# Reordering the S5 input, the gate projections and spatial mixing in a TensorE-bound block

### What is the reference?

```python
xn = rmsnorm(x, norm_gain)                                  # 1024 wide
u, v, z_a, x_b, z_b, g_a, g_b = split(xn @ w_in)            # 1024,1024,1024,512,512,1024,1024
v   = layernorm(gelu(v))
mix = w_s[h] (lower triangle) @ v, per chunk of 128 positions and head, + bias     # spatial mixing
y_a = (gelu(u) * mix * silu(z_a)) @ w_a_down
h_t = Abar h_{t-1} + Bbar x_b ; y_b = Re(C h_t) + D x_b     # S5, complex state, 32 groups of 64
p, q = split(gelu(y_b) @ w_glu)
y_b = (p * sigmoid(q) * silu(z_b)) @ w_b_down
out = rmsnorm(x + (sigmoid(g_a) * y_a + sigmoid(g_b) * y_b) @ w_out) * final_gain
```

### Which lines change?

The tile buffer `tgb` is new: the first four gate-B tiles go there, so they need not wait until the A projection has read gate-A. In steady tiles the S5 inputs go to banks 2 to 5 (`sb["b"]`), and the projections around them to 0, 1, 6 and 7. Two U tiles come before S5 input 1; S5 input 2 comes after four ZA tiles; all eight GA tiles come before spatial mixing; ZB and half of GB stand between its heads; one of the last two GB tiles moves into the middle of the B projection. The final norm of row block 2 moves behind the next tile's XB. The first tile gets gate-B tiles between the heads, and goes from three to two staging buffers at block 20 instead of 24. The weight order follows. The computation is the same.

```diff
--- before.py
+++ after.py
@@ -165,9 +165,9 @@
 BLK_AD, BLK_GLU, BLK_BD, BLK_WO = 24, 28, 32, 36
 NBLK = 40
 SEQ = ([BLK_XB, BLK_XB + 1] + list(range(BLK_V, BLK_V + 4)) + list(range(BLK_U, BLK_U + 4)) + list(range(BLK_ZA, BLK_ZA + 4))
-       + list(range(BLK_GA, BLK_GA + 4)) + [BLK_ZB, BLK_ZB + 1] + list(range(BLK_AD, BLK_AD + 4))
-       + [BLK_GB, BLK_GB + 1, BLK_GB + 2] + [BLK_GLU + 2, BLK_GLU, BLK_GLU + 3, BLK_GLU + 1] + [BLK_GB + 3]
-       + list(range(BLK_BD, BLK_BD + 4)) + list(range(BLK_WO, BLK_WO + 4)))
+       + list(range(BLK_GA, BLK_GA + 4)) + [BLK_ZB, BLK_ZB + 1] + [BLK_GB, BLK_GB + 1] + list(range(BLK_AD, BLK_AD + 4))
+       + [BLK_GB + 2] + [BLK_GLU + 2, BLK_GLU, BLK_GLU + 3, BLK_GLU + 1] + [BLK_BD, BLK_BD + 1, BLK_GB + 3]
+       + [BLK_BD + 2, BLK_BD + 3] + list(range(BLK_WO, BLK_WO + 4)))
 assert len(SEQ) == NBLK and sorted(SEQ) == list(range(NBLK))
 POS = {b: i for i, b in enumerate(SEQ)}
 SPK_A, SPK_B, SPK_C = 214, 512, 512
@@ -234,6 +234,9 @@
     b_szb = [Buf() for _ in range(4)]
     tga = P.sbuf("tga", [128, 8, ST], BF16)
     b_tga = [Buf() for _ in range(8)]
+    tgb = P.sbuf("tgb", [128, 4, ST], BF16)
+    b_tgb = [Buf() for _ in range(4)]
+    gbt = lambda ct: (tgb[:, ct, :], b_tgb[ct]) if ct < 4 else (tga[:, ct, :], b_tga[ct])
     hsh = P.sbuf("hsh", [128, 16, 2, NB], BF16)
     b_hsh = [Buf() for _ in range(4)]
     carry = P.sbuf("carry", [128, 2, 16], F32)
@@ -578,10 +581,10 @@
     b_stg = [[b_ring[6], b_ring[7]], [b_ring[8], b_ring[9]], [b_xin[2], b_xin[3]]]
     width = lambda gp: 1024 if BLK_GLU <= SEQ[gp % NBLK] < BLK_WO else 2048
     slot_of = lambda gp: gp % NR0 if gp < NBLK else (gp + NR0) % NR
-    stage_of = lambda gp: gp % 3 if gp < 24 else gp % 2
+    stage_of = lambda gp: gp % 3 if gp < 20 else gp % 2
 
     def stage_loads():
-        while ld["st"] < NBLK and ld["st"] < ld["next"] + (3 if ld["st"] < 24 else 2):
+        while ld["st"] < NBLK and ld["st"] < ld["next"] + (3 if ld["st"] < 20 else 2):
             gp = ld["st"]
             i, w = stage_of(gp), width(gp)
             op("sp", lambda e, gp=gp, i=i, w=w: e.dma_start(out=stg[i][:, 0:w], in_=wall[SEQ[gp], :, 0:w]), writes=b_stg[i], dma=True)
@@ -720,23 +723,27 @@
                                                                        rhs=ring[slot][:, o:o + 512], start=(k == 0), stop=(k == 7)),
                    reads=[b_ring[slot]] + sbufs(k), writes=[b_bank[pb + hf]])
 
+    sb = {"b": 0}
+
     def ws_group(Gs):
+        base = sb["b"]
         for G in Gs:
             for ri in range(2):
                 for j in range(L):
                     for s in range(4):
                         c0 = 256 * (G % 2) + NB * ri
                         op("pe", lambda e, G=G, s=s, ri=ri, j=j, c0=c0: e.matmul(
-                            bank(s)[:, c0:c0 + NB], lhsT=WS[32 * s:32 * s + 32, G, j, ri, :],
+                            bank(base + s)[:, c0:c0 + NB], lhsT=WS[32 * s:32 * s + 32, G, j, ri, :],
                             rhs=ub[32 * s:32 * s + 32, G, NB * j:NB * j + NB],
                             start=(j == 0), stop=(j == L - 1), tile_position=(32 * s, 0), skip_group_check=True),
-                           reads=[b_ub[G], b_ws], writes=[b_bank[s]])
+                           reads=[b_ub[G], b_ws], writes=[b_bank[base + s]])
 
     def s5_unit(G, hf):
         q0 = 4 * G + 2 * hf
         uc = 2 * G + hf
-        src = psA[:, 0:2048].rearrange("p (s g r c) -> p g r s c", s=4, g=2, r=2)[:, G % 2, :, 2 * hf:2 * hf + 2, :]
-        sb_bufs = [b_bank[2 * hf], b_bank[2 * hf + 1]]
+        base = sb["b"]
+        src = psA[:, 512 * base:512 * base + 2048].rearrange("p (s g r c) -> p g r s c", s=4, g=2, r=2)[:, G % 2, :, 2 * hf:2 * hf + 2, :]
+        sb_bufs = [b_bank[base + 2 * hf], b_bank[base + 2 * hf + 1]]
         bc4 = lambda a: a[:, q0:q0 + 2, 1:NB + 1].unsqueeze(1).to_broadcast([128, 2, 2, NB])
         sl4 = lambda i: s5t[i][:, :, :, 0:NB]
         Ta, bTa = sl4(hf), b_s5t[hf]
@@ -827,8 +834,9 @@
         elif kind == "zb":
             op("act", lambda e: e.activation(out=szb[:, ct, :], in_=bank(bk), func=AF.Silu), reads=[b_bank[bk]], writes=[b_szb[ct]])
         elif kind in ("ga", "gb"):
-            op("act", lambda e: e.activation(out=tga[:, ct, :], in_=bank(bk), func=AF.Tanh, scale=0.5),
-               reads=[b_bank[bk]], writes=[b_tga[ct]])
+            tg, b_tg = gbt(ct) if kind == "gb" else (tga[:, ct, :], b_tga[ct])
+            op("act", lambda e: e.activation(out=tg, in_=bank(bk), func=AF.Tanh, scale=0.5),
+               reads=[b_bank[bk]], writes=[b_tg])
 
     KIND = {"u": BLK_U, "za": BLK_ZA, "xb": BLK_XB, "zb": BLK_ZB, "ga": BLK_GA, "gb": BLK_GB}
 
@@ -866,6 +874,7 @@
         for ct in range(4):
             xtile("xb", ct, 4 + ct)
         if st > 0:
+            o_final(st - 1, 2)
             o_final(st - 1, 3)
         if st == 0:
             ld["cap"] = 5
@@ -885,32 +894,17 @@
         if st % SEQ_ST == 0:
             for uc in range(8):
                 op("pool", lambda e, uc=uc: e.memset(carry[:, :, 2 * uc:2 * uc + 2], 0.0), writes=[b_carry[uc]])
+        units = [(G, hf) for G in range(4) for hf in range(2)]
+        free = (6, 7, 0, 1)
+        sb["b"] = 2 if st > 0 else 0
         if st == 0:
             pm["g"] = itertools.chain(spatial_setup(), gw, w_outs(), gv)
-        if st > 0:
-            s5_first()
-            ws_group([0, 1])
-        units = [(0, 0), (0, 1), (1, 0), (1, 1)]
-        for ct in range(8):
-            xtile("u", ct, (4, 5, 4, 5, 6, 7, 4, 5)[ct])
-            if ct == 1:
-                v_norm(3)
-            if st > 0 and ct < 4:
-                s5_unit(*units[ct])
-            if st > 0 and nxt and ct >= 2 and ct < 6:
-                x_load(st + 1, ct - 2, True)
-        if st > 0:
-            ws_group([2, 3])
-        for ct in range(8):
-            xtile("za", ct, (6, 7, 4, 5)[ct % 4])
-            if ct % 2 == 1:
-                if st > 0:
-                    s5_unit(2 + ct // 4, ct // 2 % 2)
-                if st > 0 and nxt:
-                    stats_square(st + 1, ct // 2)
-        if st > 0 and nxt:
-            stats_finish(st + 1)
-        if st == 0:
+            for ct in range(8):
+                xtile("u", ct, (4, 5, 4, 5, 6, 7, 4, 5)[ct])
+                if ct == 1:
+                    v_norm(3)
+            for ct in range(8):
+                xtile("za", ct, (6, 7, 4, 5)[ct % 4])
             pump(1000)
             s5_first()
             ws_group([0, 1])
@@ -926,11 +920,32 @@
                 xtile("zb", ct, 4 + ct)
                 if ct < 2:
                     s5_unit(3, ct)
+        else:
+            s5_first()
+            for ct in range(8):
+                xtile("u", ct, (0, 1, 0, 1, 6, 7, 0, 1)[ct])
+                if ct == 1:
+                    v_norm(3)
+                    ws_group([0, 1])
+                    s5_unit(*units[0])
+                if ct > 1 and ct % 2 == 1:
+                    s5_unit(*units[ct // 2])
+                if nxt and ct >= 2 and ct < 6:
+                    x_load(st + 1, ct - 2, True)
+            for ct in range(8):
+                xtile("za", ct, free[ct % 4])
+                if ct == 3:
+                    ws_group([2, 3])
+                if ct >= 3 and ct < 7:
+                    s5_unit(*units[ct + 1])
+                if ct % 2 == 1 and nxt:
+                    stats_square(st + 1, ct // 2)
+            if nxt:
+                stats_finish(st + 1)
+            for ct in range(8):
+                xtile("ga", ct, free[ct % 4])
         for h in range(8):
-            bk = h % 4
-            if st > 0 and h == 0:
-                xtile("ga", 0, 6)
-                xtile("ga", 1, 7)
+            bk = sb["b"] + h % 4
             for C in range(4):
                 op("pe", lambda e, h=h, C=C, bk=bk: e.matmul(bank(bk)[:, 128 * C:128 * C + 128],
                                                             lhsT=vn[:, C, 128 * h:128 * h + 128],
@@ -943,16 +958,19 @@
                reads=[b_bank[bk], b_tb, b_lg], writes=[b_bank[bk]])
             op("dve", lambda e, h=h, bk=bk: e.tensor_tensor(out=gusz[:, h, :], in0=bank(bk), in1=gusz[:, h, :], op=ALU.mult),
                reads=[b_bank[bk], b_gusz[h]], writes=[b_gusz[h]])
-            if st > 0 and h < 6:
-                xtile("ga", h + 2, 4 + h % 4)
-        for ct in range(4 if st > 0 else 0):
-            xtile("zb", ct, 4 + ct)
+            if st > 0:
+                if h < 4:
+                    xtile("zb", h, free[h])
+                else:
+                    xtile("gb", h - 4, free[h - 4])
+            elif h % 2 == 1:
+                xtile("gb", h // 2, 4 + h // 2)
         if st > 0 and nxt:
             stats_bcast(st + 1)
             for k2 in range(4):
                 xt_load(st + 1, k2)
         for ct in range(8):
-            bk = ct % 4 + (4 if st == 0 else 0)
+            bk = sb["b"] + ct % 4
             proj(g0, BLK_AD, ct, 8, lambda k: gusz[:, k, :], lambda k: [b_gusz[k]], bk)
```

(21 more changed lines are left out.)

### What did one profiled run look like?

How to read it: one execution, slowest core, us unless ns; L and a number is a source line. 1 busy time by engine, 2 the same in 40 slices (tenths; PEclk the granted TensorE clock), 3 DMA queues, 4 the chain that set the end, 5 groups by cost and what they waited for, 6 DMA issues and landing times.

```text
span 2472.0 us, 44562 instructions; the slowest of 8 cores (2457.3 to 2472.0 us)
## 1 busy us (share of the span) xinstructions
PE 2236.6 (90%) x14190; PEld 1038.9 (42%) x14190; DVE 1406.3 (57%) x2565; ACT 816.9 (33%) x1190; POOL 811.1 (33%) x1349
## 2 busy tenths in 40 slices
PE   4488799999998999999899999989999998999997
PEld 1243244444444444444444444444444444444443
DVE  6672463656647365664736566473656647364663
ACT  4454242333324233232423323242333324233322
POOL 2241051422515142251514225151422516042341
PEclk9687799999999999999999999999999999999999
DMA  9478856556566665656666565766656565665642
GB/s 291 162 227 254 278 174 207 198 167 213 164 193 195 195 210 174 206 146 226 195 197 201 175 205 148 225 194 201 205 167 213 149 231 180 209 201 167 215 139 86
DMA packets 137936, 480.93 MB, mean 195 GB/s; under 512 B 15728, under 2 KB 15856, under 8 KB 133616
## 3 DMA queue, kind: packets, MB, share of 16 engines
q1 hardware_dynamic: 98352, 340.94, 43.9%
q10 hardware_dynamic: 29664, 103.56, 14.1%
q0 software_dynamic: 9696, 33.59, 3.4%
HBM read 425.57 MB, written 52.46 MB: 193 GB/s over the span
## 4 chain that ended last, share of the span: by engine, by line
PE 65%; DVE 18%; POOL 6%; issue 5%; ACT 2%; DMA 2%; DVEq 1%; POOLq 0%; ACTq 0%; SPq 0%
PE psA L698 44%; PE psA L719 15%; DVE s5b L752 6%; POOL s5b L756 2%; POOL s5b L757 2%; DVE psA L746 2%; DVE s5b L745 2%; PE psA L975 2%; DVE junk L1029 2%; DMA ring<-wall 1%; PE psA L983 1%; DVE gusz L822 1%; DVE psA L747 1%; DVE psA L748 1%; PE psA L729 1%
## 5 line engine op out<-in xcount | busy, mean ns | idle before, releaser
L698 PE MATMUL psA<-xnT,ring 128*128 128x512 bf16 x5120 | 1179.1, 388 | 57.1 <-DVE scr L306 30.2
L698 PEld LDWEIGHTS psA<-xnT,ring 128*128 128x128 bf16 x5120 | 500.6, 100 | 667.4 <-issue 132.5
L830 ACT ACTIVATE tga<-psA 128x512 bf16<-128x512 f32 x256 | 152.6, 597 | 572.7 <-PE psA L698 494.2
L1014 POOL TENSOR_TENSOR szb<-junk,szb 128x512 bf16<-128x512 bf16 x64 | 73.7, 1152 | 694.7 <-PE psA L698 622.8
L719 PE MATMUL psA<-ring,vn 128*128 128x512 bf16 x1024 | 232.7, 386 | 20.2 <-ACT ring L596 13.3
L756 POOL TENSOR_TENSOR s5b<-s5b,EC 128x512 f32<-128x512 f32 x128 | 164.3, 1283 | 235.8 <-DVE s5b L752 220.7
L1011 DVE SCALAR_TENSOR_TENSOR junk<-th,psA 128x512 bf16<-128x512 bf16 x64 | 44.0, 688 | 329.3 <-PE psA L698 326.3
L698 PE MATMUL psA<-gusz,ring 128*128 128x512 bf16 x1024 | 228.1, 384 | 2.0 <-DVE gusz L944 1.9
L632 ACT ACTIVATE junk<-xin 128x1024 bf16<-128x1024 f32 x124 | 130.7, 1054 | 294.5 <-DVE xin L793 293.6
L719 PE MATMUL psA<-ring,xnT 128*128 128x512 bf16 x1024 | 226.6, 383 | 0.0
L752 DVE TENSOR_TENSOR_SCAN s5b<-RHO,carry,psA 128x128 f32<-128x128 f32 x512 | 204.0, 461 | 20.7 <-DVE psA L748 11.3
(11 more groups left out here) (121 smaller groups left out, 2302.9 us busy)
## 6 DMA issues: line engine op xcount, KB each, us to landing
ring<-wsc SPq DMA_DIRECT2D x480, 512.0 KB, 5.1
xin<-x ACTq DMA_DIRECT2D x124, 512.0 KB, 10.6
y<-scr POOLq DMA_DIRECT2D x64, 512.0 KB, 7.1
scr<-xT ACTq DMA_DIRECT2D x62, 512.0 KB, 10.9
ring<-wsc SPq DMA_DIRECT2D x120, 256.0 KB, 6.5
ring<-wall SPq DMA_DIRECT2D x24, 1024.0 KB, 10.6
wsc<-ring SPq DMA_DIRECT2D x32, 512.0 KB, 11.0
xin<-wall SPq DMA_DIRECT2D x8, 1024.0 KB, 12.0
```

What stands on the lines that cost most here:

```text
L698: op("pe", lambda e, k=k, lt=lhs(k), rt=rhs(k): e.matmul(bank(bk), lhsT=lt, rhs=rt, start=(k == 0), stop=(k == nk - 1)), reads=bufs(k), wr ...
L830: op("act", lambda e: e.activation(out=tga[:, ct, :], in_=bank(bk), func=AF.Tanh, scale=0.5), reads=[b_bank[bk]], writes=[b_tga[ct]])
```

### What were the times without the change?

| | before |
|---|---|
| time, median of 3 runs | 2463.9 us (2463.43 to 2469.71) |
| profiled execution | 2473.8 us, span of its slowest core 2472.0 us |
| busy in the span: PE, DVE, ACT, POOL | 2236.6, 1406.3, 816.9, 811.1 us |
| one steady tile, 1011 to 1155 us: PE, DVE, ACT, POOL busy | 136.36, 83.85, 45.92, 49.20 us of 144 |
| granted TensorE clock at 1043 to 1063, 1063 to 1085, 1085 to 1098 us | 1.00, 0.92, 1.00 |
| share of the DMA engines, 1011 to 1155 us | 0.62 |

### What was predicted before the run?

The prediction took TensorE to set the pace, busy about 136 of 144 us in a steady tile. 2464 us less 112 for waits, less 12 for the clock, plus about 12 for leftovers gave 2352 us, range 2336 to 2388.

### Did it help?

Faster: a run takes 5.6% less time than it did.

The kernel after takes 2327.3 us (median of 4 runs, 2323.6 to 2331.5) against 2465.5 us before on the same chip: ratio 0.9438, interval 0.9415 to 0.9461.

A forecast was written before the change was run, and what follows sets the result against it.

The forecast's parts named there:

- Which waits go: In the 15 steady tiles, four TensorE waits (S5 input, mixing, U, output projection) vanish, 112 us, all on the path.
- What covers the scan: Before the second S5 input, six U and four ZA tiles, 17.5 us, just cover VectorE's 16.8 us of S5 units.
- The clock: Behind the 3.11 us wait, 80 matmuls take 18.24 us instead of 17.5; without it 0.8 us a tile, 12 us.
- The end of the last matmul before a pause: At TensorE's pauses in steady tiles: the forecast gave no time for this, counting only the listed waits.
- What is left or new: Leftover waits, such as the last GLU product's, and a little new in the first tile: about 12 us, 0.8 a tile.

### Why the forecast had the direction right and the size too small

**The main cause** is that TensorE, which sets the pace, no longer pauses, above all for the S5 scan on VectorE. Before, it waited in each steady tile of about 143.5 us for the S5 input (3.1 us), for spatial mixing (2.3 us), for V's layer norm (1.5 us) and at the output projection (0.4 us). After, it is busy for 133.48 us of a tile of 133.69 us, at full clock. With the second S5 input put back behind eight tiles instead of ten the kernel took 2413.9 us instead of 2327.3; with six of the gate-A tiles put back between the mixing heads and ZB and the first half of gate-B behind them, 2431.6 us; with the first S5 input put back directly behind V, 2378.0 us. Undone one at a time these moves cost 87, 104 and 51 us, together more than the 138 us that the whole change gave, so they depend on one another; no run has one of them alone.

**Which waits go: right.** The forecast counted 112 us of waits in the steady tiles. The view of waits shows all of them gone; 9.6 us of the same kind are left in the first tile, and the forecast had not counted those.

**What covers the scan: right, with hardly a margin.** The forecast set ten tiles of TensorE, 17.5 us, against 16.8 us of S5 units. After the change the last scan ends 0.34 us before the second S5 input starts. With nine tiles in front of it the kernel waited 1.29 us and took 2349.5 us.

**The clock: the step that failed, mis-sized at 12 us where about 22 were measured.** The forecast saw that behind the 3.1 us pause 80 matmuls take 18.24 us instead of 17.4, and took that 0.8 us as the whole price. It left out the matmuls between the pause and those 80: the 62 small ones of the S5 input took 1.88 us where 64 take 1.07 after the change. That is another 0.8 us, 1.6 us in that tile; over the steady tiles of all cores the mean is 1.5 us, since some tiles lost nothing and a few 2.6 to 2.9 us, and 15 tiles make 22 us. The run with eight tiles in front of the second S5 input shows that the clock has a price apart from the wait: in tiles with the same 3.03 us wait the period grew by 3.2 us where the matmuls kept their pace, and by 6.2 us in more than half of the tiles. With nine tiles and a wait of 1.29 us, the tile grew by 1.5 us and the matmuls kept their pace. The Trainium skill, in TensorE: Matmul & The Clock Gate, under "What's actually happening", says that the array runs at 1.2 GHz after idling and at 2.4 GHz once it has been busy; the trace agrees: the granted clock averages 0.74 and 0.92 in the two stretches of 5 us around the pause before, and 1.00 through the steady tile after.

**The end of the last matmul before a pause: a term put at nothing, about 13 us.** The list of waits counts idle time from the modelled end of the last matmul. In an unbroken stream the next matmul starts 0.17 us before that end (a row of 13.98 us, its successor 13.81 us later). Five pauses a tile, each 0.17 us, in 15 tiles make 13 us that no wait lists. The growth of 1.5 us for a wait of 1.29 fits that.

**What is left or new: 12 us forecast, about 13 us measured, in other places.** The forecast put 0.8 us a tile on leftovers of the waits and something new in the first tile. The B projection now loses 0.5 us a tile, 8 us in all. More than half of it (0.29 us) is what the forecast named, a few tenths for the last GLU product, which only one tile now covers; the other 0.24 us lies at the first matmul into the bank of the gate-B tile in its middle. Moving that tile back, ahead of the B projection, took the loss away, returned the 0.45 us wait of the output projection and left the tile at 133.9 us: this part of the change is worth nothing in the steady tiles. The first tile gave back about 5 us: 15 tiles shorter by 9.6 us make 144, and 138 was measured. The traces agree roughly: by the first S5 output of the second tile cores 0 to 3 were 4.3 us ahead of before (medians 391.2 and 395.5 us), where the waits gone from that tile are worth 9 us. With a spread of 7 us between those cores this is weak evidence, and cores 4 to 7 can't be used for it: in the profiled execution before they were 8 to 12 us behind the others at that point, and their steady tiles were as long as those of the others.

**The new sum.** 112 for the waits, 22 for the clock, 13 for the uncovered ends, less 8 in the B projection and 5 in the first tile, is 134 us; 138 was measured.

**What stays open.** Why the first tile loses about 5 us is only partly settled. Giving it back its third staging buffer and its late input loads did not help (2326.0 us, not told apart from 2327.3). With the last gate-B tiles and their weight block ahead of the B projection again, TensorE's waits for cast weights fell from 30 to 35 us to 19 to 30 us over the cores, and the median to 2321.5 us, but the intervals of the times overlap. Why the same wait is followed by the lower clock in some tiles and not in others is open as well.

### What carries over to other kernels?

A pause of the engine that sets the pace costs more than the view of waits lists: add the tail that its last instruction would have shared with the next, and read every row behind the pause against the same row in an undisturbed place, the short ones first, for a lower clock, in more tiles than one. When a chain on another engine has to fit under TensorE's work, count tiles between the producer and each of its consumers; moving one consumer alone hands the wait to the next one. Ten tiles were enough here and nine were not, so such a plan needs the durations from the trace.

### What did the runs show of the hardware that was not expected?

The same pause does not always have the same price. With the first S5 input put back directly behind V, a wait of 2.36 us was followed by half clock in one tile and by full clock in another of the same execution (96 matmuls in 23.04 and in 20.89 us). Over all steady tiles of the eight cores the loss comes in three sizes, nothing, 1.2 to 1.7 us and 2.5 to 2.9 us, and the shares go with the length of the wait: behind waits of 1.3 to 1.7 us (nine tiles in front of the second S5 input) 1 tile of 120 lost anything, behind 2.36 us 47 of 120, behind 3.03 us (eight tiles) 101 of 120, behind the 3.1 us of the kernel before 108 of 118. Behind waits of about 5 us (gate-A back between the heads) all 120 did. The large loss was seen in 66 tiles behind 3.03 us and in only 8 behind 3.1 us before; no run here shows why.

Four products of ZA and U back to back on VectorE took 3.38 us, 0.85 us apiece, where one alone takes 0.40 us. GpSimd was then in the products of the last S5 unit, and these took longer as well; its timeline after, in one tile of core 7:

```profile
1010.04 1.49 POOL L763 TENSOR_TENSOR s5b<-s5b,EC 128x512 f32<-128x512 f32 x1 [0.20 <-POOL carry L768]
1011.49 1.37 POOL L764 TENSOR_TENSOR s5b<-s5b,ES 128x512 f32<-128x512 f32 x1
...
1017.58 1.18 POOL L763 TENSOR_TENSOR s5b<-s5b,EC 128x512 f32<-128x512 f32 x1 [3.04 <-DVE s5b L759]
```

The Trainium skill, in SBUF — State Buffer, under "Who interferes with whom", says that a VectorE instruction with both inputs in SBUF contends with a GpSimd instruction that reads SBUF. This trace agrees: 0.85 against 0.40 us on VectorE, 1.49 and 1.37 against 1.18 us on GpSimd. It accounts for most of VectorE's higher busy time, 1450.5 us after and 1406.3 before, at the same 2565 instructions: on core 0 the 128 such products took 77.0 us in all instead of 49.2. Off the critical path it cost nothing here, but it uses up what slack the scan leaves.
